# Split cache stores, projections scaled straight from PSUM, reciprocals on VectorE and earlier row transposes in an eight-core decoder layer

**Profile.** One profiled execution on the slowest core, in us unless ns is written; L12 is line 12 of the kernel. 1 busy time (PEld: TensorE's weight loads), 2 busy tenths in 40 slices (PEclk: granted clock), 3 DMA queues, 4 the chain that ended last, 5 costly groups with the idle time before them and its releaser, 6 DMA issues.

```text
span 2722.1 us, 38182 instructions; the slowest of 8 cores (2556.6 to 2722.1 us)
## 1 busy us (share of the span) xinstructions
PE 1721.6 (63%) x12056; PEld 1093.7 (40%) x12056; DVE 1307.6 (48%) x2295; ACT 846.1 (31%) x1345; POOL 492.4 (18%) x584
## 2 busy tenths in 40 slices
PE   2778886753224225743999994477777777777710
PEld 1435554323223222421444463355555555555510
DVE  2665552259999503446444456443334333333433
ACT  1434442123223223622222223133333333333400
POOL 1322221000000002300000010233333333333200
PEclk9999997876555557866999996688888888888865
DMA  7668757567777776571544296288878788888568
GB/s 141 160 121 152 152 140 149 102 175 269 249 246 262 268 248 136 127 134 46 132 114 112 88 325 194 76 270 267 259 251 267 261 275 265 268 255 262 164 225 285
DMA packets 161914, 536.91 MB, mean 197 GB/s; under 512 B 45377, under 2 KB 61889, under 8 KB 144073
## 3 DMA queue, kind: packets, MB, share of 16 engines
q1 hardware_dynamic: 99305, 388.60, 44.5%
q10 hardware_dynamic: 6000, 85.00, 12.2%
q0 software_dynamic: 56416, 60.88, 11.7%
HBM read 578.99 MB, written 216.66 MB: 292 GB/s over the span
## 4 chain that ended last, share of the span: by engine, by line
PE 46%; DMA 24%; DVE 9%; issue 6%; another core or an unknown queue 6%; ACT 5%; POOL 2%; SPq 1%; DVEq 0%; ACTq 0%; POOLq 0%
DMA arena<-cache_k 10%; PE psum L2420 7%; PE psum L2424 6%; PE psum L2396 6%; PE psum L1901 6%; DMA kws<-arena 6%; PE psum L1908 3%; DMA arena<-yks 2%; PE psum L1988 2%; PE psum L945 2%; PE psum L2372 2%; DMA arena<-q_norm_g 1%; DMA y<-arena 1%; PE psum L2016 1%
## 5 line engine op out<-in xcount | busy, mean ns | idle before, releaser
L1419 DVE SCALAR_TENSOR_TENSOR arena<-arena 128x2048 f32<-128x2048 f32 (+1 forms) x240 | 316.3, 1318 | 26.5 <-DVE arena L1419 1.8
L2420 PE MATMUL psum<-arena 128*128 128x256 bf16 x1536 | 226.6, 295 | 144.3 <-ACT arena L2441 96.3
L1577 PE MATMUL psum<-arena 96*128 96x96 f32 (+1 forms) x512 | 100.9, 359 | 298.8 <-DMA arena<-cache_k 292.7
L2424 PE MATMUL psum<-arena 128*128 128x256 bf16 x1536 | 240.8, 298 | 57.7 <-issue 57.5
L2531 DVE TENSOR_TENSOR arena<-psum,arena 128x256 bf16<-128x256 f32 x192 | 81.5, 425 | 378.4 <-ACT arena L2457 192.6
L2420 PEld LDWEIGHTS psum<-arena 128*128 128x128 bf16 x1536 | 154.8, 104 | 198.0 <-issue 162.7
L2396 PE MATMUL psum<-arena 128*128 128x512 bf16 x768 | 202.9, 421 | 7.5 <-ACT arena L2478 6.3
L1577 PEld LDWEIGHTS psum<-arena 96*128 96x128 f32 (+1 forms) x512 | 78.0, 195 | 319.8 <-issue 317.4
L2424 PEld LDWEIGHTS psum<-arena 128*128 128x128 bf16 x1536 | 161.4, 106 | 101.2 <-issue 70.3
L2457 ACT ACTIVATE arena<-psum 128x256 f32<-128x256 f32 x192 | 73.5, 383 | 413.2 <-PE psum L2424 188.8
L1901 PE MATMUL psum<-arena 128*128 128x512 bf16 (+1 forms) x960 | 192.0, 344 | 8.8 <-ACT arena L1454 8.6
(11 more groups left out here) (332 smaller groups left out, 2887.3 us busy)
## 6 DMA issues: line engine op xcount, KB each, us to landing
arena<-w_eg SPq DMA_DIRECT2D x128, 512.0 KB, 3.9
arena<-w_eu SPq DMA_DIRECT2D x128, 512.0 KB, 4.4
arena<-w_ed SPq DMA_DIRECT2D x128, 512.0 KB, 4.1
kws<-cache_k ACTq DMA_DIRECT2D x16, 2304.0 KB, 13.5
vws<-cache_v ACTq DMA_DIRECT2D x16, 2304.0 KB, 14.4
arena<-xin SPq DMA_DIRECT2D x32, 512.0 KB, 6.0
arena<-cache_k SPq DMA_DIRECT2D x16, 1024.0 KB, 17.4
arena<-cache_v SPq DMA_DIRECT2D x16, 1024.0 KB, 15.1
```

Of the source, the lines that this page charges most:

```text
L1419: e.scalar_tensor_tensor(out=dst, in0=src, scalar=convw[:, j, i:i + 1], in1=dst, op0=ALU.mult, op1=ALU.add).then_inc(dve_done.sem, 1)
L1577: ins = e.transpose(out=bank(2 + i % 2)[:, h * 128:h * 128 + rows], in_=kv32[j // 4][0:rows, j % 4, h * 128:(h + 1) * 128], identity=ident ...
L2420: ins = e.matmul(out=bk[:, 0:CAP], lhsT=wg_[:, k, c * 128:(c + 1) * 128], rhs=xT[s % 2][:, k, :], start=(k == 0), stop=(k == 7))
L2424: ins = e.matmul(out=bk[:, CAP:2 * CAP], lhsT=wu_[:, k, c * 128:(c + 1) * 128], rhs=xT[s % 2][:, k, :], start=(k == 0), stop=(k == 7))
```

**Old kernel.**

| what | value |
|---|---|
| time of the profiled execution / span of its slowest core | 2724.32 us / 2722.1 us (core 5) |
| spans of cores 0 to 3 | 2580.4, 2569.7, 2569.8, 2589.0 us |
| spans of cores 4 to 7 | 2717.9, 2722.1, 2556.6, 2632.2 us |
| 160 to 455 us, attention: PE / DVE / ACT busy | 254.48 / 155.85 / 132.40 us |
| 580 to 1018 us, cache: PE / DVE busy, DMA share, GB/s | 138.49 / 321.14 us, 0.78, 259 |
| 1018 to 1165 us, memory: PE / DVE / ACT busy | 90.25 / 56.36 / 68.04 us |
| 1740 to 2600 us, experts: PE busy, DMA share, GB/s | 651.22 us, 0.79, 248 |
| the same kind of stretch, 1760 to 2160 us, on core 2 | DMA share 0.99, 318 GB/s |

**Reference program.**

```python
# per layer, residual stream x
h = rms_norm(x, norm_mix_g)
z_q, z_k, z_v, z_conv, z_mq, z_gate = split(h @ w_in)
q, k = rope(rms_norm(z_q)), rope(rms_norm(z_k))        # heads of 128
A = combine(dilated attention, 3 groups of windows)     # prompt: blocks; samples: gather from the cache
C = silu(layer_norm(causal_depthwise_conv(glu(z_conv), width 31))) @ w_conv_proj
M = softmax(rms_norm(z_mq) @ mem_k.T / sqrt(128)) @ mem_v @ w_mem_proj   # 256 memory tokens
x1 = x + (sig(g_a)*A + sig(g_c)*C + sig(g_m)*M) @ w_out
h2 = rms_norm(x1)
y = x1 + sum over the top 2 of 32 experts: gate * ((silu(h2 @ w_eg) * (h2 @ w_eu)) @ w_ed)
# outputs also: the samples' window buffers, k_all[:, 4:] and v_all[:, 4:] (2048 rows of 4 x 128, fp32)
```

**Change tried.**

- The scaling of a query item reads the PSUM banks itself; ScalarE's copy of the item to SBUF is gone, and the next item's projection waits for the scaling.
- The stores of 95 partitions are two stores, of 15 and of 80 partitions.
- The inverse of the memory softmax's sums is a reciprocal of 128x512 on VectorE; ScalarE's Ln and Exp are gone.
- An overflow unit's three weight matrices come with one indirect load each, in place of two.
- The next unit's row transposes stand behind the unit's first pair of products, ahead of the previous unit's down product, and the evacuations ahead of the results' scaling; the two tiles of transposes share one increment, and so do the gate and the up product.

```diff
-                e.wait_ge(act_done.sem, at["q out", c - 1])
+                e.wait_ge(dve_done.sem, at["q scale", c - 1])
+                e.wait_ge(act_done.sem, at["q sq", c - 1])
...
-            e.activation(out=qf[c % 2][0:rows, 0:nt].rearrange("p t g d -> p t (g d)"), in_=bank(0, nt).rearrange("p (t x) -> p t x", t=nt)[0:rows, :, 0:384],
-                         func=AF.Copy).then_inc(act_done.sem, 1)
-            at.mark(act_done, "q out", c)
...
-                    ins = e.scalar_tensor_tensor(out=qf[c % 2][0:rows, i, g, :], in0=qf[c % 2][0:rows, i, g, :],
+                    ins = e.scalar_tensor_tensor(out=qf[c % 2][0:rows, i, g, :], in0=bank(i)[0:rows, g * 128:(g + 1) * 128],
...
-                        e.dma_start(out=dst[12:1532].rearrange("(p r) h d -> p r (h d)", r=16)[:, 0:4, :], in_=kv32[i][1:96]).then_inc(kv_out[i].sem, 16)
+                        e.dma_start(out=dst[12:252].rearrange("(p r) h d -> p r (h d)", r=16)[:, 0:4, :], in_=kv32[i][1:16]).then_inc(kv_out[i].sem, 16)
+                        at.mark(kv_out[i])
+                        e.dma_start(out=dst[252:1532].rearrange("(p r) h d -> p r (h d)", r=16)[:, 0:4, :], in_=kv32[i][16:96]).then_inc(kv_out[i].sem, 16)
...
-                    e.activation(out=rden, in_=bank(6), func=AF.Ln).then_inc(act_done.sem, 1)
-                    at.mark(act_done, "mem ln", i)
-                    e.wait_ge(act_done.sem, at["mem ln", i])
-                    e.activation(out=rden, in_=rden, func=AF.Exp, scale=-1.0).then_inc(act_done.sem, 1)
-                    at.mark(act_done, "mem rden", i)
...
+                    e.reciprocal(out=rden, in_=bank(6)).then_inc(dve_done.sem, 1)
+                    at.mark(dve_done, "mem rden", i)
+                    e.wait_ge(dve_done.sem, at["mem rden", i])
...
-            for q in range(2):
-                e.indirect_dma_start(out=df[:, q * 2048:(q + 1) * 2048], out_offset=None, in_=w_rows[j], in_offset=bass.IndirectOffsetOnAxis(ap=widx[:, u:u + 1], axis=0),
-                                     element_offset=q * 2048, bounds_check=e_bound[1], oob_is_err=False).then_inc(wov_in[j].sem, 16)
-                at.mark(wov_in[j], "wov", u, j)
+            e.indirect_dma_start(out=df, out_offset=None, in_=w_rows[j], in_offset=bass.IndirectOffsetOnAxis(ap=widx[:, u:u + 1], axis=0),
+                                 bounds_check=e_bound[1], oob_is_err=False).then_inc(wov_in[j].sem, 16)
+            at.mark(wov_in[j], "wov", u, j)
...
-                    if c == 0 and s > 0:
-                        pe_down(e, s - 1)
-                    if c == 2 and s + 1 < len(UNITS):
-                        pe_row_tr(e, s + 1)
+                    if c == 0:
+                        if s + 1 < len(UNITS):
+                            pe_row_tr(e, s + 1)
+                        if s > 0:
+                            pe_down(e, s - 1)
...
                     if c == 0:
                         act_cast(e, 3 + 2 * s, 1)
+                        if s + 1 < len(UNITS):
+                            evac_xT(e, s + 1, 0)
                         if s > 0:
                             act_res(e, s - 1)
...
                     if c == 0:
                         dve_cast(e, 3 + 2 * s, 0)
+                        if s + 1 < len(UNITS):
+                            evac_xT(e, s + 1, 1)
                         if s > 0:
                             dve_res(e, s - 1)
                         dve_cast(e, 3 + 2 * s, 2)
```

More of the change, by code:

```diff
@@ L1034, in act_q_sq @@
             at.mark(act_done, "q sq", c)
-            if c >= 2:
-                e.wait_ge(act_done.sem, at["qb", c - 2])
-                e.wait_ge(dve_done.sem, at["q turn", c - 2])
-            e.activation(out=qf[c % 2][0:rows, 0:nt].rearrange("p t g d -> p t (g d)"), in_=bank(0, nt).rearrange("p (t x) -> p t x", t=nt)[0:rows, :, 0:384],
-                         func=AF.Copy).then_inc(act_done.sem, 1)
-            at.mark(act_done, "q out", c)
         def act_q_cast(e, c):
@@ L1114, in dve_q_rot @@
             e.wait_ge(pool_done.sem, at["q rstd", c])
-            e.wait_ge(act_done.sem, at["q out", c])
+            if c >= 2:
+                e.wait_ge(act_done.sem, at["qb", c - 2])
+                e.wait_ge(dve_done.sem, at["q turn", c - 2])
             for i in range(nt):
                 for g in range(3):
-                    ins = e.scalar_tensor_tensor(out=qf[c % 2][0:rows, i, g, :], in0=qf[c % 2][0:rows, i, g, :],
+                    ins = e.scalar_tensor_tensor(out=qf[c % 2][0:rows, i, g, :], in0=bank(i)[0:rows, g * 128:(g + 1) * 128],
                                                  scalar=qss[c % 2][0:rows, i * 3 + g:i * 3 + g + 1], in1=gq[0:rows, :], op0=ALU.mult, op1=ALU.mult)
@@ L1705, in pe_mq @@
                     if i > 0:
-                        e.wait_ge(act_done.sem, at["mem ln", i - 1])
+                        e.wait_ge(dve_done.sem, at["moT", i - 1])
                     for m in range(2):
@@ L1710, in pe_mq @@
                     at.mark(pe_done, "mem d", i)
-                    if i > 0:
-                        e.wait_ge(dve_done.sem, at["moT", i - 1])
                     for m in range(2):
@@ L1758, in act_mq @@
         def act_mq(e):
-            for it in range(23):
+            for it in range(22):
                 if it < 17:
@@ L1833, in dve_mq @@
                     g0, h = (i // 4) * 512, i % 4
-                    e.wait_ge(act_done.sem, at["mem rden", i])
+                    e.wait_ge(pe_done.sem, at["mem d", i])
+                    if i > 0:
+                        e.wait_ge(dve_done.sem, at["moT", i - 1])
+                    e.reciprocal(out=rden, in_=bank(6)).then_inc(dve_done.sem, 1)
+                    at.mark(dve_done, "mem rden", i)
+                    e.wait_ge(dve_done.sem, at["mem rden", i])
                     e.wait_ge(pe_done.sem, at["mem o", i])
@@ L2300, in pool_gather @@
             if s >= 3:
-                e.wait_ge(pe_done.sem, at["row tr", s - 3, 1])
+                e.wait_ge(pe_done.sem, at["row tr", s - 3])
             for tt in range(2):
@@ L2372, in pe_row_tr @@
                     ins = e.transpose(out=bank(6 + tt).bitcast(BF16)[:, k * 128:(k + 1) * 128], in_=xv[:, k, :], identity=ident_b)
-                ins.then_inc(pe_done.sem, 1)
-                at.mark(pe_done, "row tr", s, tt)
+            ins.then_inc(pe_done.sem, 1)
+            at.mark(pe_done, "row tr", s)
         def pe_down(e, s):
@@ L2419, in pe_moe @@
                     for k in range(8):
-                        ins = e.matmul(out=bk[:, 0:CAP], lhsT=wg_[:, k, c * 128:(c + 1) * 128], rhs=xT[s % 2][:, k, :], start=(k == 0), stop=(k == 7))
-                    ins.then_inc(pe_done.sem, 1)
-                    at.mark(pe_done, "eg", i)
+                        e.matmul(out=bk[:, 0:CAP], lhsT=wg_[:, k, c * 128:(c + 1) * 128], rhs=xT[s % 2][:, k, :], start=(k == 0), stop=(k == 7))
                     for k in range(8):
@@ L2426, in pe_moe @@
                     at.mark(pe_done, "eu", i)
-                    if c == 0 and s > 0:
-                        pe_down(e, s - 1)
-                    if c == 2 and s + 1 < len(UNITS):
-                        pe_row_tr(e, s + 1)
+                    if c == 0:
[3 more added lines that the diff above has]
+                            pe_down(e, s - 1)
             pe_down(e, len(UNITS) - 1)
         def evac_xT(e, s, tt):
-            e.wait_ge(pe_done.sem, at["row tr", s, tt])
+            e.wait_ge(pe_done.sem, at["row tr", s])
             if s >= 2:
@@ L2452, in act_moe @@
                     i = s * 4 + c
-                    e.wait_ge(pe_done.sem, at["eg", i])
                     if i >= 3:
@@ L2465, in act_moe @@
                     if c == 2:
-                        if s + 1 < len(UNITS):
-                            evac_xT(e, s + 1, 0)
                         act_cast(e, 4 + 2 * s, 1)
@@ L2539, in dve_moe @@
                         dve_cast(e, 4 + 2 * s, 0)
-                    if c == 2 and s + 1 < len(UNITS):
-                        evac_xT(e, s + 1, 1)
                     if c == 3:
```

**After the run.** Faster: a run takes 3.0% less time than it did.

The changed kernel takes 2663.06 us in the median of four runs (2653.16 to 2668.15), the kernel before 2745.61 us (2727.66 to 2758.92); the ratio is 0.9699, with a 95% interval of 0.963 to 0.9768. Its profiled execution took 2668.15 us, with a span of 2666.3 us on core 0. The profiled execution of the kernel before, 2724.32 us, was faster than all four that the median is taken from, so the two profiles lie 55.8 us apart and the medians 82.6 us.

What follows compares the result with a forecast made beforehand. Each stage had its own bound: TensorE's order and query banks in attention, data movement in the cache stage, VectorE in memory, TensorE's waiting products in the experts. 50 - 75 + 38 - 40 = -27 us gave 2728 us, range 2650 to 2800.

Steps and rivals of the forecast that it cites:

- +50 us for attention: Attention stage: the next query projection waits for the scaling, about 4 us more in each of 16 steps, +50 us.
- -75 for the cache stores: Cache stage: 95-partition stores split into 15 and 80 balance the load, 27.5 to 23 us a sample, -75 us over 16.
- +38 for the memory sums: Memory stage: VectorE's 128x512 reciprocal costs 3.35 us against a 3.8 us pass already filled to 2.9, about +38 us over 16.
- -40 for the experts: Expert stage: earlier evacuations hide much of TensorE's 144.3 us wait on cores 4 and 5; its slow issue stays, -40 us.
- the fewer loads: Expert stage: fewer loads for the overflow units' weights, counted as nothing.
- The fewer increments: Expert stage: shared increments for row transposes and for gate and up products, counted as nothing.

**Why the prediction was right in direction and off in size.**

The forecast was 2728 us with a range of 2650 to 2800, 18 to 25 us below the kernel before; 2663.06 us came. The sum had four terms: +50 us for attention, -75 for the cache stores, +38 for the memory sums and -40 for the experts. By the profiles they were +94.4, -48.0, +48.1 and -151.3. That the time lay inside the range is in part luck: the expert term was 111 us too small, and the three others were off by 81 us the other way.

**The main cause of the gain is in the expert stage, on the cores that set the time.** Before, in nearly every execution a pair of cores lagged there: 854.7 us on the slowest, 687 to 700 us on undisturbed ones. On such a core, what TensorE completes is seen several us late behind a run of GpSimd's indirect DMA issues, and the row transposes and their evacuation stood at the end of a unit, where all of the delay fell on the next unit. The change meets this twice. Moving the transposes and evacuations alone took the kernel to 2618.5 us and left 746.2 us on the slowest core; halving the number of overflow loads alone left 768.9 us; the whole change leaves 703.4 us, where the stage moves data on 0.95 of the DMA engines' time and the cores no longer differ by more than 16 us. The hold-up itself is not gone: TensorE's gaps in the expert stage for which the profile shows no wait still come to 43.8 and 59.8 us on cores 0 and 1 of the changed kernel, and to nothing on core 5, which needed 688.3 us. It is hidden behind the data movement, which holds an undisturbed core as well. The prediction's -40 us was this term mis-sized, in two steps. It had seen the wait in front of the gate product (144.3 us, 96.3 of them for the evacuated rows) and discounted it, because part was TensorE's own slow issue, but the move alone took 108 us off the slowest core's stage. And it counted the fewer loads as nothing, where they alone took 86 us off; the two overlap, and together they took 151.3. The loads act on the slow issue itself: with them in quarters the kernel took 2880.62 us, and with all but the first unit's left out 2597.23, each time with the same 213 MB moved in the stage. The fewer increments were rightly counted as nothing: cut alone, they left a slow core at 850.5 us.

**Attention.** The prediction said that the next projection waits some 4 us more for the scaling in each of 16 steps, +50 us. The mechanism was right, but the count was wrong, and a second effect was left out. There are 36 items, and the wait comes at 28 of them and not at 16: the loop of projection, square, sum, inverse root and scaling takes 10.28 us in the item looked at and 10.3 in the mean, so that 69.5 us of idle time were added. And in the idling stretch the granted clock fell from 0.92 to 0.84, a mean that mixes the two levels of 2.4 and 1.2 GHz, so that the same 1759 matmuls took 25.5 us more. Together 95 us by the engine's busy time, 94.4 from first to last projection, on the slowest core. A projection's matmul took 344 ns on average before and 408 after.

**Cache stores.** 15 and 80 rows in place of 95 were expected to bring 75 us; this brought 48.0 us on the slowest cores compared, and about 60 us by the middles of the two ranges. It was right in kind, and its size was an estimate that came out too large (16 samples at 27.5 less 23 us are 72 us, too, and not 75). The waits for stores fell by 147 us, but those for loads grew by 40, and SyncE's own issue of a cache_k load went from 0.36 us in the median to 1.61, all with a DMA share of 0.99, while the rate rose only from 259 to 286 GB/s: the stage came to a new bound at some 25.5 us for a sample, where 23 had been estimated. That the 95 rows had been on few of the 16 engines fits this and is not shown. The split stores were not run by themselves; but no other part touches the stage, and the kernels with the split show 404.6 to 427.0 us and those without it 470.6 to 491.6.

**Memory sums.** The prediction put a reciprocal on VectorE into a loop of 3.8 us in which that engine was already busy for 2.9, +38 us over 16 passes; the mechanism was right and the size near. The reciprocal of 128x512 was worked out from two smaller ones as 3.35 us and measured 3.351. The loop grew from 3.8 to 6.1 us, and the stage by 48.1 us where 38 had been said; the middles of the ranges over all cores are 41 us apart.

The two losses are not noise around a gain. With ScalarE's copy and its Ln and Exp put back, the changed kernel took 2516.56 us, 146.5 us less.

**What to carry to other kernels.**

An operation moved to another engine to unload it costs what it does to the release of its PSUM bank: a cheap copy that frees the bank early can be worth far more than its 0.8 us, while the engine that it unloads (ScalarE, 122.63 of 265 us busy) was no bound. When the cores of one program differ, take stages core by core before pricing anything: the slowest core's waits are the ones that count, and an undisturbed core shows how much can be won before the next bound, here data movement at 0.96, takes over. Put work whose result another engine must hand back early in a unit, and issue indirect DMAs few and whole.

**What was not expected of the hardware.**

- A pair of neighbouring cores can run the same program 150 us slower in one stage, and the pair changes between executions, on one chip among cores 4 to 7 (seven executions), on another among cores 0 to 3 (seven more). With 192 indirect loads of the overflow weights, cores 0 to 3 took 960.5 to 1003.1 us and the others 701.8 to 707.5. Why a core is affected is open: no run here tells it.
- On an affected core an indirect load issued by GpSimd, with its 144 small packets, costs 1.5 to 1.8 us of the stage on average, though the issue occupies GpSimd for 1.0 us and the data moved in the stage is the same with and without it. How the one holds up the other (TensorE's issue, or the way by which its completion is reported) the trace does not show; it shows completions seen late, by 5.7 us in one unit of the experts on core 4 of the kernel before, and gaps named "issue".
- A reciprocal on VectorE took 258, 1753 and 3351 ns for 16, 256 and 512 fp32 columns, 6.2 ns for a column, while a product of the same 512 columns took 692 ns. The Trainium skill's page "VectorE: DVE Perf Modes", section "First, the fixed hardware budget", calls it an iterative divide with a repeat count of 8; that it is several times dearer than a product agrees.
